# Attention scores and probability-value products issued one head after the other instead of in alternating halves of the TensorE array

## The edit

Before, the score matmuls of a group go through two pairs of heads, and within a pair each of the three products is issued for the head in partitions 0 to 63 and then for the head in partitions 64 to 127. The mix alternates in the same way between the output halves. After, both loops go through the four heads in the order of `HEADS`: all products of one head, then all of the next, so that two heads of the lower half come first and two of the upper half follow. Operands, destinations, the number of instructions and all waits and signals are the same.

```diff
-                    for pair in range(2):
+                    for w, u in enumerate(HEADS):
+                        base = (u % 2) * HD
                         for n_, (a_, b_) in enumerate(((0, 0), (0, 1), (1, 0))):
-                            for half in range(2):
-                                u, base = HEADS[2 * half + pair], half * HD
-                                last = e.matmul(ps[:, b0 + half, pair * T:pair * T + nk],
-                                                q_t[a_][base:base + HD, g["q"] + pair, g["m"] * P:(g["m"] + 1) * P],
-                                                k_t[b_][base:base + HD, g["k"](u), 0:nk], start=n_ == 0, stop=n_ == 2)
+                            last = e.matmul(ps[:, b0 + w // 2, (w % 2) * T:(w % 2) * T + nk],
+                                            q_t[a_][base:base + HD, g["q"] + u // 2, g["m"] * P:(g["m"] + 1) * P],
+                                            k_t[b_][base:base + HD, g["k"](u), 0:nk], start=n_ == 0, stop=n_ == 2)
...
-                    for pair in range(2):
+                    for w, u in enumerate(HEADS):
+                        base = (u % 2) * HD
                         for kt in range(g["nk"]):
-                            for half in range(2):
-                                w, base = 2 * half + pair, half * HD
-                                v = g["v"](HEADS[w])
-                                last = e.matmul(ps[base:base + HD, 6 + par, pair * P:(pair + 1) * P], qkv[:, kt, v:v + HD],
-                                                probs_t[:, par, kt, w, :], start=kt == 0, stop=kt == g["nk"] - 1)
+                            last = e.matmul(ps[base:base + HD, 6 + par, (u // 2) * P:(u // 2 + 1) * P],
+                                            qkv[:, kt, g["v"](u):g["v"](u) + HD], probs_t[:, par, kt, w, :],
+                                            start=kt == 0, stop=kt == g["nk"] - 1)
```

## What the kernel has to compute

```python
scores = jnp.einsum('bnqkgd,bnskd->bnkgqs', qb, kw).astype(jnp.float32) * scale
...
scores = scores + alibi[None, None]
scores = jnp.where(mask[None, :, None, None], scores, -jnp.inf)
...
p = jax.nn.softmax(logits, axis=-1)[..., :-1]
out = jnp.einsum('bnkgqs,bnskd->bnqkgd', p.astype(vw.dtype), vw)
```

## The kernel as it stood

| | |
|---|---|
| median of 3 runs | 1323.47 us (1322.22 to 1323.71) |
| profiled execution | 1322.22 us, span 1320.4 us |
| TensorE matmul busy | 1270.2 us (96%) |
| VectorE busy | 900.9 us (68%) |
| ScalarE busy | 697.2 us (53%) |
| GpSimd busy | 138.2 us (10%) |
| score matmuls, line 768 | 192, from 332.8 to 658.6 us |
| mix matmuls, line 793 | 224 records, from 343.0 to 668.4 us |

### Profiler output for the unedited kernel

How to read it: one execution, slowest core, us unless ns; L and a number is a source line. 1 busy time by engine, 2 the same in 40 slices (tenths; PEclk the granted TensorE clock), 3 DMA queues, 4 the chain that set the end, 5 groups by cost and what they waited for, 6 DMA issues and landing times.

```text
span 1320.4 us, 19354 instructions
## 1 busy us (share of the span) xinstructions
PE 1270.2 (96%) x7906; PEld 1131.7 (86%) x7906; DVE 900.9 (68%) x1151; ACT 697.2 (53%) x893; POOL 138.2 (10%) x168
## 2 busy tenths in 40 slices
PE   8999999999699999999899999999999999899997
PEld 7888888889588888899678888889999989888886
DVE  6876655566946655666867666678898876766666
ACT  5445555555845555544745444447876764344441
POOL 0000000003603000010000000000325342000000
PEclk9999999999899999999899999989999999999999
DMA  8675666646139766576135555544454435555551
GB/s 274 195 241 162 194 191 191 191 160 192 33 113 216 235 189 185 178 203 197 33 128 192 192 191 191 191 145 152 151 160 128 129 97 181 171 192 191 191 192 64
DMA packets 214888, 224.52 MB, mean 170 GB/s; under 512 B 7312, under 2 KB 192016, under 8 KB 214672
## 3 DMA queue, kind: packets, MB, share of 16 engines
q1 hardware_dynamic: 211472, 213.41, 50.7%
q10 hardware_dynamic: 2304, 7.77, 1.8%
q0 software_dynamic: 1024, 2.10, 1.0%
HBM read 222.20 MB, written 1.05 MB: 169 GB/s over the span
## 4 chain that ended last, share of the span: by engine, by line
PE 78%; DVE 11%; ACT 5%; issue 2%; POOL 2%; DMA 1%; DVEq 0%; SPq 0%; ACTq 0%
PE ps L496 20%; PE ps L707 18%; PE ps L487 12%; PE ps L507 7%; PE ps L517 5%; DVE wlo L1509 3%; PE ps L668 2%; PE ps L967 2%; ACT whi L1082 2%; PE ps L468 2%; PE ps L470 2%; PE ps L469 2%; PE ps L479 2%; POOL bias L2179 1%; DVE ssm_taps L1918 1%
## 5 line engine op out<-in xcount | busy, mean ns | idle before, releaser
L1509 DVE TENSOR_TENSOR wlo<-raw,whi 128x2048 fp32r<-128x2048 f32 x202 | 463.2, 2300 | 154.0 <-ACT whi L1082 153.3
L1082 ACT ACTIVATE whi<-raw 128x2048 fp32r<-128x2048 f32 x202 | 384.6, 1908 | 65.4 <-PE ps L707 29.4
L496 PE MATMUL ps<-act,whi 128*128 128x512 f32 x1264 | 300.3, 390 | 0.0
L496 PEld LDWEIGHTS ps<-act,whi 128*128 128x128 f32 x1264 | 234.9, 188 | 47.2
L487 PEld LDWEIGHTS ps<-act,wlo 128*128 128x128 f32 x1416 | 181.0, 191 | 7.1 <-DVE wlo L1509 1.0
L487 PE MATMUL ps<-act,wlo 128*128 128x256 f32 x1416 | 183.9, 283 | 0.5 <-DVE wlo L1509 0.5
L1129 ACT ACTIVATE low_sb<-ps 128x512 f32<-128x512 f32 x88 | 52.4, 595 | 183.3 <-PE ps L487 183.3
L507 PE MATMUL ps<-whi,act 128*128 128x256 f32 x736 | 135.5, 286 | 1.0 <-DVE act L1590 0.9
L507 PEld LDWEIGHTS ps<-whi,act 128*128 128x128 f32 x736 | 116.2, 194 | 2.2 <-DVE act L1590 1.2
L707 PE MATMUL ps<-whi,hidhi 128*128 128x512 f32 x368 | 114.1, 391 | 0.0
L707 PE MATMUL ps<-wlo,hidhi 128*128 128x512 f32 x368 | 113.7, 390 | 0.0
(11 more groups left out here) (234 smaller groups left out, 1757.2 us busy)
## 6 DMA issues: line engine op xcount, KB each, us to landing
raw<-in_mlp_w SPq DMA_DIRECT2D x128, 512.0 KB, 4.4
raw<-in_ffn_w_gate_up SPq DMA_DIRECT2D x88, 512.0 KB, 5.2
raw<-in_ssm_w_in SPq DMA_DIRECT2D x50, 512.0 KB, 4.8
raw<-in_ffn_w_down SPq DMA_DIRECT2D x44, 512.0 KB, 5.2
raw<-in_conv_w_in SPq DMA_DIRECT2D x24, 512.0 KB, 4.7
raw<-in_attn_w_in SPq DMA_DIRECT2D x18, 512.0 KB, 5.0
raw<-in_ssm_w_out SPq DMA_DIRECT2D x16, 512.0 KB, 4.3
raw<-in_attn_w_qkv SPq DMA_DIRECT2D x12, 512.0 KB, 4.5
```

Of the source, the lines that this page charges most:

```text
L496: e.matmul(bank2(b + f), hi[:, k, f * P:(f + 1) * P], act[:, :, k, :], start=k == 0, stop=False, skip_group_check=True)
L1082: e.activation(whi[s][:, :], raw[s][:, :], ACT.Copy).then_inc(*rounded.up(c))
L1509: e.tensor_tensor(wlo[s][:, :], raw[s][:, :], f32(whi[s][:, :]), ALU.subtract).then_inc(*split.up(c))
```

## On the chip

Run time went up by 0.53%.

The changed kernel takes 1329.01 us (median of 6 runs, 1327.71 to 1329.58) against 1322.34 us for the kernel before on the same chip: 6.7 us more, ratio 1.0053, 95% interval 1.0038 to 1.0067. So it is slower, by a little under half of the 14 us that were forecast.

The account below looks back on a forecast made before the run. TensorE was taken to bound the second attention, GpSimd's biases and VectorE the first. Of 23 us added TensorE work, waits absorb about 8; 11 plus 4 us stay, rounded to +14 us: 1337.5 us, range 1330 to 1343.

Parts of the forecast that it names:

- the 14 us that were forecast: Whole kernel: 14 us slower, 15 us rounded down a little for the clock; slower was given a chance of 0.92.
- pairs run side by side before: Scores before the change: two matmuls, one per array half, start every 0.11 us and run at the same time.
- TensorE becomes the bound of the second attention: Second attention: TensorE sets the pace after the change, so about 11 us of the added work stay as loss.
- the overlap does not vanish: Scores and mix of full groups: the prediction had each head alone in its half, 1.5 us more per group.
- twelve single steps of 0.11 us in place of six double ones: Scores of a full group (256 keys): 12 steps instead of 6, 0.65 us more per group.
- 0.85 us more for the mix: Mix of a full group: 16 records take about 1.9 us alone in their half, 0.85 us more.
- the groups with 128 keys: Four small groups of the first attention: scores unchanged, half a mix, 0.4 us more each, 1.7 us together.
- 23 us of added TensorE work: Both attentions: 18 us from twelve full groups, 1.7 us from four small ones, some 3 us from the half-speed clock.
- 8 us of them taken up by waits: TensorE's waits in both attentions, 11.3 us: about 8 us can soak up added work, each stage's first wait cannot.
- 15 us left: Loss after the waits: about 11 us in the second attention and about 4 us in the first.
- the clock: Granted clock, at 0.50 for part of the work: may come back sooner on a busier TensorE, trimming 15 to 14 us.
- The rival named in the prediction: Scores: weight loads set the 0.11 us and overlap without alternation; 1323.5 or 1322 us; within 0.2% 0.05, faster 0.03.

## Looking back

### Why the prediction was wrong

In what follows a group is one tile of 128 queries with four heads. Twelve of the sixteen groups are full (256 keys), four are small (128 keys, first attention). Each runs its scores, then turns its probabilities, then mixes them with the values. The two lower heads use one half of the array (of its rows in the scores, of its columns in the mix), the two upper heads the other.

**The cause.** The change costs 6.7 us because it puts two heads of the same half next to each other. That it is this order and nothing else about going head by head is shown by one kernel: with all products of a head still together, but the heads in the order lower, upper, lower, upper, the kernel takes 1321.99 us against 1321.07 us for the kernel before, ratio 1.0001 (0.9992 to 1.0011). The order acts in two ways. First, matmuls in different halves, which ran side by side, now do so only in part: in a full group, at the full clock, the scores take 1.05 in place of 0.69 us and the mix 1.31 in place of 0.82 us from first to last start, with the same instructions. In the second attention of the profiled executions the loss is 2.9 us, with the clock at half speed for the same 10.2 us in both kernels. Second, the runs have a lower granted clock, with a median of 0.984 against 0.989 and 0.988 in two sets of 21 runs of the kernel before. How much each way costs is only estimated below.

**Right: pairs run side by side before, and TensorE becomes the bound of the second attention.** The prediction read from two score matmuls starting every 0.11 us, against one of the same width over the whole array, that pairs overlap. After the change the turns in the middle of the second attention follow each other every 3.79 us without a wait of TensorE, against 3.4 to 3.7 us with a wait in each before. The Trainium skill, TensorEngine Tiling (Array Packing), section Key Properties, says that different tiles can execute weight loads and matmuls in parallel; the trace of the kernel before agrees, with two starts 0.003 to 0.007 us apart.

**Wrong: the overlap does not vanish.** This is the step that failed. The prediction put twelve single steps of 0.11 us in place of six double ones for the scores (0.65 us more) and 0.85 us more for the mix. Measured are 0.36 and 0.49 us. Behind it is the assumption that no matmul of the upper half runs while one of the lower half does. It doesn't hold: the first score matmul of the third head, which is the first in the upper half, starts ahead of all three of the second head. With the products of the upper heads in reverse order, so that the records could be told apart, this was seen directly, 657.225 us against 657.336 us. So the second and third heads overlap fully in the scores (nine steps), and in the mix the upper half joins with the fifth of the lower half's eight records. In both the free half started when three matmul records of the busy half were still ahead of it in the program. The Trainium skill, TensorE: Matmul & The Clock Gate, section Part 3: Packing small matmuls — row/col tiling (The mechanism), says that matmuls are strictly first in, first out in their starts; here the starts were not, across the two halves, and the measurement decides. What it says in the same place of weight loads, that they are pulled ahead when the row group differs, fits the scores: in the kernel with the reversed products the third head's first weight load starts at 657.223 us, the second head's second one at 657.332 us, while the first head's last matmul (657.218 us) is under way. In the mix the halves differ in columns and not in rows, and the upper half ran ahead all the same.

**Wrong: the groups with 128 keys.** The prediction left their scores unchanged and gave their mix 0.4 us more. It is the other way round. Their mix has only four records in each half, and from first to last start it is 0.39 us in place of 0.38 us at the full clock. Their scores grow from 0.62 to 0.87 us: a score matmul with 128 columns occupies its half for the same 0.11 us as one with 256, as two lines of the changed kernel show:

```profile
333.26 0.27 PE L767 MATMUL ps<-k_lo,q_hi 64*128 64x128 f32 x1
333.37 0.27 PE L767 MATMUL ps<-k_hi,q_lo 64*128 64x128 f32 x1
```

**The sum, again with measured terms.** Forecast were 23 us of added TensorE work, 8 us of them taken up by waits, 15 us left. (Two small slips are in it: the mix was put at 1.9 in place of 1.09 us, which is 0.81 and not 0.85 us more, and waits of 1.9 us for the second buffer of probabilities were left out.) The page of the profile shows 11.3 us more of matmul busy time (1281.5 - 1270.2). TensorE's waits ahead of the turns, for all buffers of probabilities, fell from 7.6 to 5.0 us in the first attention and from 5.6 to 3.1 us in the second, so 5.1 us were taken up. 11.3 - 5.1 = 6.2 us, against 5.7 us between the two spans. The waits took up 2.9 us less than forecast, which by itself would have made the loss larger; the added work, 11.7 us less than forecast, is what made the prediction too high.

**Wrong in sign: the clock.** The prediction let the clock come back sooner on a busier TensorE. In the first attention it came back later: in the profiled executions it was at 0.50 for 10.2 us before and 13.7 us after, though TensorE showed matmuls nearly without a gap from 340.3 to 347 us in both. The length varies: with nothing changed but the order of the three products in the upper heads, one execution had 23.9 us. The mean clock over all runs of a kernel says more, and it falls when the scores go head by head. With only the mix head by head, the kernel lost 3.2 us and its runs had a mean clock of 0.988. With only the scores head by head, it lost 5.0 us at a mean clock of 0.983, with 20.5 us at half speed in the first attention, though the scores add less TensorE time than the mix. In 21 runs of the kernel before beside these it was 0.989. The changed kernel's own runs have 0.984; of the runs of the kernel before beside them only the profiled one has its clock on record, 0.987.

How much of the 6.7 us is clock? With the same matmuls on zeros added in TensorE's waits, the two orders were 2.5 us apart, at mean clocks of 0.993 (alternating) and 0.995 (head by head). As the alternating one had the lower clock, overlap alone should be worth at least about 2.5 us. In the second attention, where both profiled executions ran at 1.00, it is 3.3 us. An estimate from this is 3 to 4 us for overlap, and the rest, about as much, for the longer time at half clock. A second estimate, from the 21 runs of the kernel before on each of two chips: there 0.001 less of mean clock went with 0.6 to 1.0 us more time, so the 0.004 to 0.005 between the two orders would be 2 to 5 us. Both are rough. In the first attention no run shows the two orders at the same clock, so the split is not shown.

**The rival named in the prediction** was that weight loads set the pace and that therefore nothing would change. That nothing changes has fallen: the score steps are single for six of nine places, and each takes as long as a double one. What sets the 0.11 us of a step within one half is open. That it is the same for 128 and for 256 columns speaks against the number of columns alone and would fit the weight load, which is the same in both; no run tests it.

**Open** is also why the scores head by head keep the clock down for longer. The runs show that it goes with them, and not by what it is set off.

### What to carry to other kernels

Small matmuls that use half of the array's rows or columns run side by side with those of the other half, and this is worth keeping in the order of issue: but alternating head by head (three or four matmul records in one half, then as many in the other) was as good as strict alternation to within about 1 us. What costs is a longer run in one half, here six or eight records, since the other half started only when three of them were left. When such a change is costed, count the steps that really turn single. Look at the granted clock of the stage too, in more than one execution: here the profiled executions without added matmuls ran the first attention at half speed for anything from 10.2 to 23.9 us, and at that clock a score step took 0.21 us in place of 0.11 us.

### What the runs showed of the hardware that was not expected

- Matmuls of different array halves start out of program order: in the scores a matmul overtook three older ones of the other half (657.225 against 657.336 us). In the mix, whose halves are columns, the second half joined with the fifth of the first half's eight records, again ahead of three.
- A score matmul with 128 columns takes the same step as one with 256, 0.11 us at the full clock and 0.21 us at half.
- The time at half clock differed between kernels that do the same work in another order: 10.2 us in the first attention when all alternates, 20.5 us when only the scores go head by head (one execution each; the median of the mean clock is 0.989 and 0.983).
- Adding 88 matmuls on zeros to the kernel before raised the mean clock from 0.988 to 0.993 and left the time the same (ratio 1.0000, 0.9991 to 1.0009): in the profiled executions the second attention became 1.8 us shorter, the first 1.6 us longer.
